# Multiplications into an unread bank around two mixtures of experts

### What does this kernel compute?

```python
def moe_ffn(h, router_w, router_bias, w_gate, w_up, w_down):
    scores = softmax(hf @ router_w)                  # hf: 256 x 1024, 16 experts
    sel = scores + router_bias                       # 4 groups of 4 experts
    grp = argmax(top_k(sel by group, 2).sum(-1))
    e_idx = two best experts of the group; wts = their scores, normalised
    ...
    ys = (silu(xb @ w_gate[e]) * (xb @ w_up[e])) @ w_down[e]   # 1024 x 1024 each
    out = zeros.at[slot_tok].add(ys * slot_w)

# second_block, layer i: attention for i = 0, hyena for i = 1
x = layer_norm_2(ALPHA * x + g1 * y, ...)
f = moe_ffn(x * (1 + sc2) + sh2, ...)
x = layer_norm_2(ALPHA * x + g2 * f, ...)
```

### What was edited?

`keep_busy` multiplies the identity with a constant table of 256 columns into a bank that is not read, n times. It is called in `mixture` behind the transposes (2), behind the first tile's router products (1), behind the products with alpha (3), ahead of the first gather (1), behind it (2), behind the turn of the gathered tokens (3), and behind the last scatter (8). The bank is the seventh or eighth, or the one of "up" behind the last scatter.

```diff
+            def keep_busy(bank, n):
+                for _ in range(n):
+                    mm(bank[:, 0:N], C("ident"), C("rcnt", 0, N), True, True)
...
+                unread = banks[:, BANKS + 1, :]
+                pe.wait_ge(evicted[BANKS + 1], group_uses[BANKS + 1])
                 for t in range(TT):
                     turn_tile(("m", L), X, t, x_ready, 4 * L + t + 1, by4=True)
                     if t == 0:
                         bank = take(pe, g)
+                    keep_busy(unread, 2)
                     for k in range(KC):
...
+                    if t == 0:
+                        keep_busy(unread, 1)
                 finish(x, g)
...
                     mm(banks[:, n, :], C("alpha"), X[:, n // 2, n % 2 * 512:n % 2 * 512 + 512], True, False)
+                keep_busy(unread, 3)
                 g = ("pos", L)
...
                 g = ("g0", L)
+                keep_busy(unread, 1)
                 bank = take(pe, g, 0)
                 pe.wait_ge(onehot_first, L - 1)
                 finish(gather(bank), g)
+                keep_busy(unread, 2)
                 wait_evicted(pe, g)
                 g = ("x0", L)
                 finish(turned(take(pe, g, 1), XG), g)
+                keep_busy(bank, 3)
...
                     scatter(True)
+                    keep_busy(banks[:, SPOT["up"][0], :], 8)
```

### Where does the old version spend its time?

How to read it: one execution, slowest core, us unless ns; L and a number is a source line. 1 busy time by engine, 2 the same in 40 slices (tenths; PEclk the granted TensorE clock), 3 DMA queues, 4 the chain that set the end, 5 groups by cost and what they waited for, 6 DMA issues and landing times.

```text
span 2432.6 us, 26231 instructions
## 1 busy us (share of the span) xinstructions
PE 2284.0 (94%) x10416; PEld 1359.6 (56%) x10416; DVE 1005.8 (41%) x2156; ACT 345.4 (14%) x705; POOL 54.5 (2%) x98
## 2 busy tenths in 40 slices
PE   6999999999999999999999999999899999999987
PEld 4888698458887884476653333333397533333332
DVE  4365656758566567124642211111235521111112
ACT  1221111001211110011531111111100111111111
POOL 0100000002000000000000000000000000000000
PEclk9999999999999999999999999999999999999999
DMA  9745968846468688521066999999944469999996
GB/s 318 259 172 198 332 230 304 316 177 225 160 238 308 241 302 295 202 96 52 36 258 276 429 428 429 428 429 428 411 183 153 156 278 429 429 428 428 429 428 286
DMA packets 163268, 705.80 MB, mean 290 GB/s; under 512 B 7280, under 2 KB 16752, under 8 KB 137584
## 3 DMA queue, kind: packets, MB, share of 16 engines
q1 hardware_dynamic: 158512, 691.49, 72.2%
q0 software_dynamic: 4672, 13.14, 1.5%
HBM read 699.33 MB, written 5.28 MB: 290 GB/s over the span
## 4 chain that ended last, share of the span: by engine, by line
PE 73%; DMA 20%; DVE 3%; ACT 2%; issue 1%; SPq 1%; DVEq 0%; ACTq 0%
PE banks L613 72%; DMA ring<-in_exp_w_down_dram 19%; DMA ring<-in_w_ada_dram 1%; ACT UT L1400 1%; PE banks L670 0%; DVE acc L1766 0%; DVE acc L1739 0%; ACT arena L1591 0%; SPq L2564 0%; DVE arena L2172 0%; DVE arena L2179 0%; PE banks L1149 0%; PE banks L991 0%; ACT arena L1435 0%; SPq L2640 0%
## 5 line engine op out<-in xcount | busy, mean ns | idle before, releaser
L613 PE MATMUL banks<-ring,arena 128*64 128x512 f32 (+2 forms) x3776 | 974.8, 592 | 80.3 <-DVE arena L2179 29.1
L613 PE MATMUL banks<-UT,ring 128*128 128x256 f32 (+1 forms) x3696 | 730.3, 357 | 8.5 <-ACT UT L1400 3.9
L613 PEld LDWEIGHTS banks<-ring,arena 128*64 128x64 f32 (+1 forms) x3776 | 359.9, 147 | 658.3 <-issue 617.3
L613 PEld LDWEIGHTS banks<-UT,ring 128*128 128x128 f32 x3696 | 624.9, 193 | 87.3 <-issue 13.6
L1766 DVE SCALAR_TENSOR_TENSOR acc<-ring,cact,acc 128x512 f32<-128x512 f32 x280 | 212.7, 760 | 9.9
L2171 DVE TENSOR_TENSOR arena<-arena,banks 128x512 f32<-128x512 f32 x32 | 33.9, 1060 | 440.4 <-PE banks L613 440.4
L1564 ACT ACTIVATE arena<-banks 128x512 f32<-128x512 f32 (+1 forms) x96 | 65.2, 679 | 797.6 <-PE banks L613 758.5
L613 PE MATMUL banks<-arena 64*128 64x512 f32 (+4 forms) x752 | 120.2, 431 | 3.7 <-ACT arena L1435 2.1
L2179 DVE TENSOR_TENSOR arena<-banks,acc 128x512 f32<-128x512 f32 x32 | 22.1, 692 | 208.7 <-PE banks L613 208.7
L613 PEld LDWEIGHTS banks<-arena 64*128 64x128 f32 (+2 forms) x752 | 59.6, 171 | 69.1 <-issue 55.3
L613 PE MATMUL banks<-ring,XN 128*128 128x512 f32 (+1 forms) x192 | 73.1, 540 | 2.8 <-DVE XN L1936 2.8
(11 more groups left out here) (250 smaller groups left out, 1442.6 us busy)
## 6 DMA issues: line engine op xcount, KB each, us to landing
ring<-in_exp_w_gate_dram SPq DMA_DIRECT2D x64, 2048.0 KB, 22.1
ring<-in_exp_w_up_dram SPq DMA_DIRECT2D x64, 2048.0 KB, 25.2
ring<-in_exp_w_down_dram SPq DMA_DIRECT2D x64, 2048.0 KB, 17.1
ring<-in_w_in_dram SPq DMA_DIRECT2D x26, 2048.0 KB, 14.2
ring<-in_mod_w_dram SPq DMA_DIRECT2D x24, 2048.0 KB, 9.1
ring<-in_w_ada_dram SPq DMA_DIRECT2D x20, 2048.0 KB, 8.2
ring<-in_w_up_dram SPq DMA_DIRECT2D x16, 2048.0 KB, 9.2
ring<-in_w_down_dram SPq DMA_DIRECT2D x16, 2048.0 KB, 9.5
```

The source lines that it names most:

```text
L613: return nc.tensor.matmul(o, lhs, rhs, start=start, stop=stop)
```

### What were the times without the change?

| what | before |
|---|---|
| profiled execution | 2434.49 us |
| its span | 2432.6 us |
| mean granted TensorE clock | 0.986 |
| granted clock, 1240 to 1260, 1260 to 1280, 1280 to 1300 us | 1.00, 0.76, 0.90 |
| granted clock, 1740 to 1760, 1760 to 1780, 1780 to 1800 us | 0.87, 0.87, 1.00 |
| granted clock, 1940 to 1960, 1960 to 1980, 1980 to 2000 us | 0.76, 0.92, 1.00 |
| DMA in the loops, 1340 to 1700 and 2040 to 2380 us | 428 GB/s each |
| the chain that ended last | PE 73%, DMA 20%, DVE 3% of the span |

### What was predicted before the run?

Where the change acts, TensorE's short waits and lower clock were taken as the only limit; 2.0 + 2.0 + 1.0 + 1.7 + 3.0 = 9.7 us saved, less about 1 us, gave 2423.5 us, range 2419 to 2431.

### Did it help?

The kernel needs nearly the same time, 0.24% less.

The changed kernel took 2426.65 us (median of 20 runs, 2423.74 to 2432.73) beside 2433.11 us for the kernel before. The medians differ by 6.5 us. The ratio, 0.9976 with a 95% interval of 0.9970 to 0.9982, makes it 5.8 us faster, between 4.4 and 7.3. Two of the 20 runs took 2432.05 and 2432.73 us, at a mean granted clock of 0.992 and 0.991, where the others have 0.993 to 0.995.

What follows compares the result with a forecast made beforehand.

Steps and rivals of the forecast that it cites:

- The sum ahead of the loops: Ahead of both loops and in the second's first expert: 2.0 + 2.0 + 1.0 + 1.7 us saved if the clock holds.
- router and transposes: Ahead of each loop: 16 router products save 1.8 us of 3.60, the transposes a little; 2.0 us in each mixture.
- the choice of experts in the first: First mixture: choice ready at 1283.37, TensorE came at 1284.78 behind slow products with alpha; some 1.0 us of that goes.
- the second mixture's first expert: Second loop's start: first expert's gate and up took 15.65 us, a later one's 13.95; 1.7 us saved.
- The gain goes through the loops: Time saved ahead of expert 0's first product reaches the end, as weight loads pacing the loop need buffers expert 0 frees.
- the part behind the first mixture's last scatter: Eight multiplications (3.6 us) fill most of 4.62 us of waiting for VectorE's layer norm; products and transposes save 3.0 us.
- The strongest way to the other side: Clock still falls at thin 16-column products; three multiplications behind alpha run late, about 2.5 us per mixture: 2437 us; slower: 0.07.
- the rival: Ahead of the loops, the clock still falls because the router's products stay thin; 2437 us, chance of slower 0.07.
- the allowance of 1 us: About 1 us taken off the gain for multiplications that land just ahead of work that had become ready.

### Why was the prediction right in the sum and wrong in one step?

**The main cause is TensorE's clock ahead of the loops.** Before, TensorE waited in gaps of 0.2 to 2 us there; the granted clock fell to its lower level at 1270.23 us in the first mixture, for 13.65 us, and at 1939.24 us in the second, for 10.24 us, and the mean of the stretches was 0.73 and 0.79. With products of 256 columns in the gaps it was 1.00 in both, and the stretches went from 25.28 to 22.18 us and from 24.42 to 22.29. With the same instructions cut to one column the clock fell again, the stretches took 27.84 and 28.14 us, and the kernel was 6.3 us slower than before. So it is the work in the gaps that held the clock, not the instructions. The Trainium skill, page "TensorE: Matmul & The Clock Gate", part 1, says that a clock gate passes all or half of the pulses, as a monitor sets it by how busy the array has been; the traces agree on the two levels (granted 1.00 and 0.50; 1.07 and 1.89 us for two equal groups of eight router products). Which of the added products ahead of the loop are needed was not tried one by one.

**The sum ahead of the loops was right.** The prediction had 2.0 us for router and transposes in each mixture, 1.0 for the choice of experts in the first, 1.7 for the second mixture's first expert: 6.7 us. Measured from the first transposes to the router's end, the time went from 11.80 to 9.79 us and from 11.81 to 9.78. From there to the products for the places in the list it went from 5.93 to 4.70 and from 4.88 to 4.69, and from the second loop's first gate to its second from 28.94 to 27.25. With 0.23 us lost behind the places in the list, that is 6.92 us. The prediction took off about 1 us for added products that stand ahead of work that is ready; what can be read of that is the 0.23.

**The gain goes through the loops.** The loops took 458.48 us before and 458.29 after in the first mixture, and 431.21 and 431.06 from expert 1's gate in the second. They run at the pace of the weight loads (428 GB/s), and these wait for the buffers that expert 0 frees, so a loop that starts earlier ends earlier by as much.

**The step that failed was the part behind the first mixture's last scatter.** The prediction said that nothing but VectorE's layer norm sets the wait there, and had the eight products filling it and giving 3.0 us of clock. They cost about 1 us: the hyena block's transposes came 8.29 us behind the scatter, 6.61 before, and the products behind them gave back 0.71. That wait was not VectorE's alone. A product put behind the jump out of the mixture's code, waiting on nothing, started 6.48 us behind the scatter's start in the kernel before, 0.80 us after X was ready, and 8.19 us in the changed kernel; with the eight alone taken out the transposes were back at 6.62. TensorE leaves the mixture by a jump over the other form of the loop, and the code behind it comes late; the eight stand ahead of that jump and hold it back. The profiles show a transfer of 0.02 MB on the instruction queue q8 there, which starts 3.7 us behind the scatter in the kernel before and 5.6 us in the changed one; in six profiles, with and without the eight, the first product behind the jump starts 1.4 to 1.7 us after its end. That TensorE waits for this transfer is inferred from these times, as no run moves the transfer alone. The Trainium skill, page "Runtime: NRT & Kernel Launch", section "Instruction fetch mechanics", says that a taken branch to a target outside of the instruction memory's window forces a fetch by DMA before execution goes on; the transfer that starts 3.7 and 5.6 us behind the scatter agrees.

Nor did the eight hold the clock: 2.66 us without work followed them, the clock fell at 1752.46 us, 0.58 us ahead of the transposes, and these took 1.94 us as before. It stayed low for 6.83 us instead of 10.24, which fits the 0.71 us that came back. In the kernel with one column ahead of the loops, which keeps the eight, the transposes ran at full clock (1.06 us) and the clock fell later, for 3.42 us; there the stretch from the scatter to the second tile's products took 23.89 us, beside 24.42 in the changed kernel, 23.62 with the eight alone taken out and 23.45 in the kernel before.

The profile before had a sign of it. The chain that ended last (start, us, what) shows X's last step ending at 1756.50, then 0.92 us of "issue", then the transposes at 1757.42:

```profile
1755.21 1.29 DVE X L1842
1756.50 0.92 issue
1757.42 1.10 PE banks L670 x4
```

The other pieces of "issue" from 1742 to 1775 us last 0.02 to 0.32 us. The wait of 4.62 us was put down to VectorE because its semaphore came last.

The strongest way to the other side, in which the clock falls all the same because the router's products are thin, did not come in the changed kernel's profile: the granted clock was 1.00 in both stretches after. It came in a mild form in two other profiles, with the same added products ahead of the loops, one with the eight behind the scatter taken out and one with a product added behind the jump. In each the clock fell for 3.4 us in one of the two mixtures, and that stretch took 22.91 and 22.86 us instead of some 22.2; why was not settled. So the added products held the clock in four of the six stretches of these three profiles. The kernel with one column shows that the rival was near, as the clock then fell at the same products as before.

So the forecast of 8.6 us (from 2432.1 to 2423.5) compares with 5.8 measured (4.4 to 7.3). The difference is in the main the part behind the scatter, 3.0 forecast and -1.0 measured, less most of the allowance of 1 us. That the time still fell within the forecast range (2419 to 2431) is no merit of that step: the gain ahead of the loops was large enough to carry it.

### What carries over to other kernels?

Where short gaps let TensorE's clock fall and the stage that follows gates a stream of loads, unread products of real width in the gaps can buy back the low-clock time; price each gap with the products' duration at full clock and see that none delays ready work. Be wary of such filler ahead of a jump: here 3.72 us of it made the code behind arrive 1.7 us later, and so lengthened the wait that it was meant to fill. An "issue" remnant behind a wait that is clearly longer than the others (0.92 us beside at most 0.32 here) can mean that the wait had a second reason; a single product that waits on nothing, put behind the jump, measures it.

### What did the runs show of the hardware that was not expected?

Products of one column in the same gaps were worse than empty gaps: 27.84 us ahead of the first loop against 25.28, and 28.14 against 24.42 ahead of the second. Around the first mixture's start the clock fell three times, where it fell once with the gaps empty.

The clock fell without a long gap: in the kernel before TensorE worked without a pause from 1249.78 to the end of the transposes at 1268.16, then waited 1.21 us, and in the eight thin products that followed (1269.37 to 1270.44) the clock fell, at 1270.23 us.

The code behind a jump came late on TensorE: the instruction queue's transfer of 0.02 MB starts 3.7 us behind the last scatter's start, and a product that waits on nothing starts 6.48 us behind it.

The profiles came to the first mixture anywhere from 1264.28 to 1271.50 us, although no product was added ahead of it. That is as much as the whole gain, so two profiles were compared stage by stage and not by their spans.
